# Loading two halves of a weight in one transfer with rows of 16384 bytes

### What is the reference?

```python
D_MODEL, SEQ, N_MEM = 1024, 256, 256
PEER_HEADS, PEER_NKEYS, PEER_TOPK = 8, 128, 16
h_n = rmsnorm(h, norm_mix_g[l])
proj = h_n @ w_in[l]                      # q, k, v of groups A and B
...
o_a = merge_heads(dilated_window_attention(qa, ka, va))
o_b = merge_heads(stick_breaking_attention(qb, kb, vb))
mixed = jnp.concatenate([rmsnorm(o_a, out_norm_g_dil[l]), rmsnorm(o_b, out_norm_g_sb[l])], axis=-1)
h = h + mixed @ w_out[l]
h = h + memory_cross_attention(rmsnorm(h, norm_mem_g[l]), rmsnorm(mem, norm_memtok_g[l]), ...)
h_n = rmsnorm(h, norm_ffn_g[l])
# peer_ffn: q = x @ w_q; top 16 of 128 x 128 keys per head; then for each token
ue, ve = jnp.take(u, experts, axis=0), jnp.take(v, experts, axis=0)
act = jax.nn.gelu(jnp.einsum('td,thkd->thk', xc, ue), approximate=False)
y = jnp.einsum('thk,thkd->td', g * act, ve)
h = h + y
```

### Which lines change?

From half 8 on, halves are loaded two at a time: one transfer for halves n and n+1 (n even), from memory in which row p of both stands together (the host lays the weights out so), to slots that are neighbours. Each partition receives 16384 bytes. The transfer is issued when both slots are free, and whoever needs either half waits for the whole pair. Halves 0 to 7, and all that is computed, stay as they were.

```diff
--- before.py
+++ after.py
@@ -103,6 +103,8 @@
 
 AHEAD = 4
 SLOT = [n % WSLOTS for n in range(NW - AHEAD)] + [WSLOTS + i for i in range(AHEAD)]
+
+SINGLE = WSLOTS
 
 
 CONST = {}
@@ -331,6 +333,8 @@
             return ring[SLOT[n]].rearrange("p (k n) -> p k n", k=4)
 
         def weights_landed(engine, n):
+
+            n -= n % 2 if n >= SINGLE else 0
             engine.wait_ge(w_loaded[SLOT[n]], 16 * (SLOT[:n].count(SLOT[n]) + 1))
 
         def w_done(u, a=1):
@@ -368,13 +372,16 @@
         @block.sync
         def _(sp):
             def load_weights(first, last):
-                for n in range(first, last):
+                for n in range(first, min(last, SINGLE)):
+                    sp.dma_start(ring[SLOT[n]], weights[n]).then_inc(w_loaded[SLOT[n]], 16)
+                for n in range(max(first, SINGLE), last, 2):
                     if n == NW - AHEAD:
                         sp.wait_ge(w_used, w_done(V_A))
                         sp.wait_ge(mk_turned, 1)
-                    elif WSLOTS <= n < NW - AHEAD:
-                        sp.wait_ge(w_used, n - WSLOTS + 1)
-                    sp.dma_start(ring[SLOT[n]], weights[n]).then_inc(w_loaded[SLOT[n]], 16)
+                    elif n < NW - AHEAD:
+                        sp.wait_ge(w_used, n + 1 - WSLOTS + 1)
+                    both = weights[n:n + 2].rearrange("u p n -> (u p n)").rearrange("(p m) -> p m", p=P)
+                    sp.dma_start(room[:, SLOT[n] * WHALF:][:, 0:2 * WHALF], both).then_inc(w_loaded[SLOT[n]], 16)
 
             sp.dma_start(x_rows[:, 0, :], x[0:P]).then_inc(loaded_x[0], 16)
             sp.dma_start(x_rows[:, 1, :], x[P:SEQ]).then_inc(loaded_x[1], 16)
@@ -1514,6 +1521,8 @@
     units[O_MEM] = blocks(np.asarray(w_o_mem)[0], 1)[0]
     units.update(zip((PEER0, PEER1, PEER2, PEER3), blocks(np.asarray(w_q_peer)[0], 4)))
     weights = np.stack([np.split(units[u], 2, axis=1)[a].reshape(P, WHALF) for u, a in ORDER])
+    for n in range(SINGLE, NW, 2):
+        weights[n:n + 2] = weights[n:n + 2].transpose(1, 0, 2).reshape(2, P, WHALF)
     weights[0] = weights[0].reshape(P, 2, FIRST).transpose(1, 0, 2).reshape(P, WHALF)
     keys = np.ascontiguousarray(np.asarray(peer_sub_keys)[0].reshape(2 * PH, NKEY, P).transpose(2, 0, 1)).reshape(P, WHALF)
     mixed_g = np.concatenate([np.asarray(out_norm_g_dil)[0], np.asarray(out_norm_g_sb)[0]])
```

### Where does the old version spend its time?

The page is one execution under the profiler, slowest core; times in us unless marked ns, Lnnn a source line. Parts: engine busy times, 40 slices in busy tenths (PEclk is TensorE's granted clock), DMA queues, the critical chain, the costliest instruction groups (busy, mean ns, idle before and its releaser), DMA issues.

```text
span 222.7 us, 3862 instructions; the slowest of 8 cores (219.9 to 222.7 us)
## 1 busy us (share of the span) xinstructions
PE 136.5 (61%) x1504; PEld 97.3 (44%) x1504; DVE 125.5 (56%) x425; ACT 69.1 (31%) x168; POOL 51.1 (23%) x57
## 2 busy tenths in 40 slices
PE   6799899999999996988826224006506032140533
PEld 6689788888867874764502111002202010010200
DVE  0399784598773626312487459897435453345630
ACT  4662379749834532113350620110000000000000
POOL 4000026000000000000152333333444343478100
PEclk9999999999999999999995855556675558555755
DMA  6999999999999999999999999999999999999931
GB/s 198 279 318 325 340 330 324 355 334 335 350 327 330 346 328 346 341 346 337 338 319 334 327 337 341 343 343 327 350 335 340 335 341 349 338 338 320 327 127 29
DMA packets 11138, 70.86 MB, mean 318 GB/s; under 512 B 1264, under 2 KB 1648, under 8 KB 3440
## 3 DMA queue, kind: packets, MB, share of 16 engines
q1 hardware_dynamic: 5840, 37.00, 49.8%
q0 software_dynamic: 5184, 33.56, 44.3%
q10 hardware_dynamic: 96, 0.07, 0.1%
HBM read 70.48 MB, written 0.13 MB: 317 GB/s over the span
## 4 chain that ended last, share of the span: by engine, by line
DMA 47%; PE 25%; DVE 9%; ACT 6%; issue 6%; POOL 3%; SPq 2%; POOLq 1%; DVEq 0%; ACTq 0%
DMA room<-uv_rows,expert_i 33%; DMA room<-weights 9%; PE ps L472 8%; DMA room<-uv_rows,halved_i 5%; PE ps L484 3%; PE ps L563 3%; ACT w_hi L864 2%; POOL room L455 2%; PE ps L797 2%; PE ps L720 2%; PE ps L497 1%; POOLq L134 1%; PE ps L545 1%; PE ps L745 1%; PE ps L730 1%
## 5 line engine op out<-in xcount | busy, mean ns | idle before, releaser
L797 PE MATMUL ps<-room,k_memt 128*32 128x256 f32 x256 | 28.8, 615 | 66.2 <-DVE k_memt L1457 60.2
L448 POOL DMA_INDIRECT room<-uv_rows,expert_i x28 | 33.9, 1212 | 122.8 <-DVE expert_i L1414 73.2
L1447 DVE SCALAR_TENSOR_TENSOR room<-room,mem_rows 128x1024 f32<-128x1024 f32 x32 | 38.8, 1225 | 36.2 <-DMA room<-uv_rows,expert_i 33.2
L797 PEld LDWEIGHTS ps<-room,k_memt 128*32 128x32 f32 x256 | 10.5, 161 | 83.8 <-DVE k_memt L1457 66.6
L1062 ACT ACTIVATE acts<-dots,root_of 128x4 f32<-128x4 f32 (+1 forms) x9 | 2.7, 297 | 71.4 <-DVE room L1447 71.4
L563 PE MATMUL ps<-room,turned 128*32 128x256 f32 x192 | 13.3, 423 | 6.6 <-DMA room<-weights 6.2
L1116 DVE TENSOR_TENSOR ring_lo<-room,w_hi 128x2048 fp32r<-128x2048 f32 x6 | 13.7, 2291 | 5.4 <-ACT w_hi L864 5.3
L484 PE MATMUL ps<-stage,x_rows 128*128 128x256 f32 x64 | 14.2, 381 | 0.0
L484 PEld LDWEIGHTS ps<-stage,x_rows 128*128 128x128 f32 x64 | 12.1, 190 | 2.0 <-issue 0.4
L563 PEld LDWEIGHTS ps<-room,turned 128*32 128x32 f32 x192 | 6.6, 119 | 11.7 <-issue 8.7
L864 ACT ACTIVATE w_hi<-room 128x2048 fp32r<-128x2048 f32 x5 | 9.6, 1914 | 6.3 <-DMA room<-weights 6.3
(11 more groups left out here) (220 smaller groups left out, 251.2 us busy)
## 6 DMA issues: line engine op xcount, KB each, us to landing
room<-weights SPq DMA_DIRECT2D x31, 1024.0 KB, 16.0
x_rows<-x SPq DMA_DIRECT2D x2, 512.0 KB, 4.5
room<-weights SPq DMA_DIRECT2D x2, 512.0 KB, 8.1
mem_rows<-mem SPq DMA_DIRECT2D x1, 1024.0 KB, 25.1
stage<-keys SPq DMA_DIRECT2D x1, 1024.0 KB, 10.0
room<-uv_rows,expert_i POOLq DMA_INDIRECT x28, 11.5
flag_bytes<-flags SPq DMA_DIRECT2D x1, 128.0 KB, 24.8
room<-uv_rows,halved_i POOLq DMA_INDIRECT x8, 12.5
```

The lines of the kernel that those rows point to most:

```text
L448: pool.indirect_dma_start(out=place, out_offset=None, in_=uv_rows, in_offset=bass.IndirectOffsetOnAxis(ap=expert_i[:, j // TOPK, j % TOPK: ...
L797: ins = pe.matmul(ps[q * OWN:(q + 1) * OWN, 5, 0:FQ], spread[:, j, :], gathered[j % GSLOTS][:, D + q * FQ:][:, 0:FQ], start=(j == 0), stop ...
L1447: dve.scalar_tensor_tensor(row, row, 1.0, x_rep, ALU.mult, ALU.mult, accum_out=dots[:, j:j + 1]).then_inc(dots_done, 1)
```

### How fast was the old version?

| | |
|---|---|
| median of 3 runs | 224.97 us (223.87 to 235.21) |
| the profiled execution's own time | 224.7 us |
| its span (slowest core) | 222.7 us (the cores: 219.9 to 222.7) |
| PE / DVE / ACT / POOL busy | 61% / 56% / 31% / 23% of the span |
| moved by DMA | 70.86 MB, mean 318 GB/s |
| queue of the weights (q1) | 5840 packets, 37.00 MB |
| queue of the gathers (q0) | 5184 packets, 33.56 MB |
| weights, from issue to landing | 1024 KB each, median 16.0 us |
| chain that ended last | DMA 47%, PE 25%, DVE 9%, ACT 6% |
| first gather issued in that chain | 112.33 us |

### What was predicted before the run?

The prediction took the transfer of weights and, behind it, of expert rows to bound the kernel. Its sum was 225.0 + 0.5 - 1.0 = 224.5 us, range 221.8 to 227.6.

### Faster or slower?

Slower: a run takes 3.6% more time than it did.

The kernel took 231.98 us (median, 231.09 to 234.47) against 224.62 us before on the same chip: a ratio of 1.036, with a 95% interval of 1.033 to 1.040. The profiled execution took 232.74 us, its slowest core 230.9 us.

A forecast was written before the change was run, and what follows sets the result against it.

The forecast's parts named there:

- some 3 us of older work is still queued: At 60.5 us, when halves 16 and 17 go out as a pair: no DMA gap, or one well under 1 us.
- the sentence on the other side: Before the gathers: split and transfer delays add, leaving the DMA idle, 1.8 + 2.5 us, giving 229.3 us; slower by over 2%: 0.07.
- the delay of half 8: At ScalarE's split of half 8: pair lands at 45.0 us, split and chain start 1.8 us later, costing 0 to 1.8 us.
- Long rows: In the weight transfers of 24 halves: halving a packet cost of some 20 ns gives at most 1.9 us; half counted.

### Why was the prediction wrong?

The forecast was 224.5 us, no change. The kernel took 231.98 us against 224.62 us.

**Main cause.** A half is 1 MiB of a weight, and each slot of the ring holds one. The transfer of halves 16 and 17 went out too late, because it waits for both slots and the second is free some 9 us after the first (on the slowest core before, half 16 went out at 51.2 us and half 17 at 60.5). The DMA, which has to bring all weights before the last projections can run, ran dry near 60 us. On one core of the profile after it moved 49 and 33 GB/s in the stretches 61 to 63 us, where 336 and 352 GB/s stood before, and over the eight cores it lost 5.0 us of transfer time up to 112 us. With the pairs issued and awaited together, but as single transfers with rows of 8192 bytes as before, the kernel was 1.0145 times as slow (1.012 to 1.017), and on another chip 1.0144. With halves 16 and 17 alone as a pair it was 1.0108, with halves 8 and 9 alone 1.0026, with the ten other pairs alone 1.0028. All of the loss lies ahead of the gathers: the first of them went out at 109.9 to 111.2 us before and at 112.3 to 120.3 us after, and from there to the end a core took 109 to 112 us in both kernels.

**The step that failed.** The prediction said that when the pair goes out, "some 3 us of older work is still queued", so that there is no gap or one under 1 us. This was worked out from the moment at which the last half lands. Two things were wrong in it.

1. A landing time is that of the last of 16 engines. In the profile after, halves 14 and 15 landed at 63.2 us, but the rate fell from 59 us on and the DMA share was 0.12 from 61 us: the remaining 3 us were the tail of a few engines, not 3 us of work for all. With this pair alone, which went out at 60.2 us on the core looked at, nearly the forecast moment, the rate was 168 GB/s in the stretch 60 to 62 us. The prediction had the landing of the transfer and not the share of the engines. The bytes would have told it. Up to 60.5 us the slowest core before had moved about 19.1 MB (316 GB/s), and the inputs and halves 0 to 17 issued by then are 21.2 MB. The 2.1 MB or so left were halves 16 and 17 themselves, and nothing older was queued beside them. The sum of the prediction had no term for a gap.
2. The two delays were added only in the sentence on the other side. Half 8, which TensorE needs at once for K_MEM, landed with half 9, and that moved everything behind it by about 2 us, and with it the moment at which the slots of halves 16 and 17 were free: the pair went out at 62.7 us on core 0 after, not at 60.5. With only these two pairs, on another chip, it went out at 62.4 to 63.0 us on the cores with the full clock. From 56 to 66 us the eight cores lost 1.1 us of transfer with the pair of 16 and 17 alone (301.5 GB/s on average against 338.9 before) and 3.7 us with all twelve pairs (212.8 GB/s). The prediction's sentence on the other side (the delays add and leave the DMA idle, 1.8 + 2.5 us) named the mechanism that came, at an estimate of 229.3 us. It is no part of the forecast: a time slower by over 2% had a chance of 0.07 there.

**What was right: the delay of half 8.** The prediction said that half 8 would land at 45.0 us and be split 1.8 us late. The split began at 45.23 us on the slowest core, 2.1 us later than the 43.12 on the slowest core before, and TensorE's work on it at 47.28 instead of 45.41 us. By itself it cost 0.6 us, inside the 0 to 1.8 us given. What it does together with the later pair is the second point above.

**Long rows: a gain of 1.0 us was counted, and none came.** With ten pairs of 16384-byte rows at nearly the old issue times the packets of the weights' queue fell from 5840 to 4400, and its 37.00 MB took 111.8 us of engine time against 110.9. The cost per packet was worked out from two slices of 320 and 327 GB/s at the tail of the gathers. Slices with rows of 8192 bytes alone have such rates too (319 at 111 to 117 us, below the 320 that the prediction gives as the least, and 327 at 122 to 128 us), so these two did not show a cost of short rows. The Trainium skill, "DMA: Bandwidth & Descriptors", section "Where 436 GB/s comes from", gives about 358 GB/s as the memory's limit for one core and says that this side binds transfers from HBM. The trace agrees in that the rate does not follow the row and stays below that figure: from 10 to 56 us the eight cores moved 335 to 336 GB/s on average before, with ten pairs, with all twelve, and with short rows. On the two other chips they moved 326 to 329 GB/s, again with either row. No run here shows that the memory is the limit.

**The rest of the 3.6%.** The change measured 1.036, and 1.029 and 1.021 on two other chips; its pattern of issue with short rows measured 1.0145 and 1.0144. In each of the four runs of the result two or four neighbouring cores with mean clocks of 0.73 to 0.75 set the time. The slowest of them took 229.3 to 232.7 us; the slowest of the other cores took 226.5 to 228.4 us, against 222.7 in the profile before. So 4 to 6 us are there with the usual clock, and 2 to 4 us more come with the low clock. In the profiled run these were cores 6 and 7, with 228.3 and 230.9 us. There the granted clock was full (2.4 GHz) until 52 us and 0.81, between its two levels, from then until past 124 us. Attention took longer, and the first gather went out at 119.0 and 120.3 us, against 112.3 to 117.0 on the other six. A second gap (244 and 284 GB/s on core 7) opened where the gathers began. On these two cores TensorE waited at most 1.2 us for the last weights, on the other six 5.0 to 8.1: there the slower engines and no longer the DMA held back the first gather.

What brings the 0.81 stays open. It is not the long rows: the clock fell at the same place, 52 us, in a kernel with 8192-byte rows and the same waits. It fell 4 to 5 us after TensorE had waited at 44 to 48 us and started again, and in the profile with that wait taken out it did not fall there. But a low clock came in two of six runs of that kernel and in 9 of 41 of the kernel before. In one profile with only the two costly pairs, two cores fell to 0.81 at 16 us, with no wait before it, beside two that fell at 52 us. The Trainium skill, "TensorE: Matmul & The Clock Gate", section "Seeing it yourself", describes a peak-current limit that holds a die at 13/16 of the clock while several of its cores run dense matmuls. The value agrees with the 0.81 here; its reach doesn't, as cores 4 and 5 of the same die kept the full clock beside 6 and 7 at 0.81.

Two smaller parts are not separated either. First, the change cost more than its issue pattern with short rows even on cores with the usual clock: the slowest of these took 226.5 to 228.4 us, with short rows 225.2 to 226.3. Half 8 was split 0.7 us later and half 16 went out 1.2 us later than with short rows (means of eight cores: 45.1 and 63.0 us against 44.4 and 61.8), and 0.7 us later on the third chip, so the single long transfer may cost a further 1 us. Second, on the third chip a run of the change took 235.0 us with no core under a mean clock of 0.75. Its three slowest cores were granted the lower level, 0.50 or 1.2 GHz, from 110 to 120 us, behind a pause of TensorE at 108 us, and issued their first gather at 119.2 to 120.2 us; the other five did so at 113.7 to 117.2 us. On the slowest of the six cores with the usual clock in the result the clock was 0.50 at 110 to 112 us as well. How much of the loss is this was not measured.

### What carries over to other kernels?

Where a ring of slots feeds a saturated DMA, pairing slots takes one slot's lead away from the queue at every pair; look for the longest stretch between two releases, and add every delay that the change itself puts ahead of that release. Judge what is queued by bytes still to move, or by the share of busy engines, and not by when the last transfer lands: here a landing 3 us away meant engines that were already idle. Doubling the rows from 8192 to 16384 bytes, and so halving the packets, bought nothing in this kernel. When a change delays an engine, read its granted clock behind the delay too: part of this loss was clock, and the mean over the span hides a spell of a few us.

### What did the runs show of the hardware?

- The tail of a transfer over 16 engines was long: 4 us from the first fall of the rate (59 us) to the landing (63.2 us) of 2 MiB, with nothing behind it in the queue.
- A granted clock of 0.81 was held for some 75 us by two neighbouring cores, with the other two of the die at full clock; in other runs four or six cores had mean clocks below 0.75.
- Cores whose granted clock fell to 0.50 between 100 us and their first gather, behind a pause of TensorE, were the slowest of their execution: three cores of the change on the third chip (231.8 to 233.2 us against 225.6 to 231.2), and one core of the kernel with ten pairs (224.1 us against 220.6 to 223.2; its first gather at 114.7 us against 110.7 to 111.7).
- Chips differ by more than most of these effects: the kernel before took 224.8, 229.2 and 229.0 us on three of them, so only ratios on one chip were compared. The DMA rate from 10 to 56 us differed as well: 335 to 337 GB/s on the first of these, 326 to 329 on the other two.
